# MLP down products: one two-by-two block of each taken with seven half products in place of eight

**Profile.** One profiled execution on the slowest core, in us unless ns is written; L12 is line 12 of the kernel. 1 busy time (PEld: TensorE's weight loads), 2 busy tenths in 40 slices (PEclk: granted clock), 3 DMA queues, 4 the chain that ended last, 5 costly groups with the idle time before them and its releaser, 6 DMA issues.

```text
span 1106.3 us, 13497 instructions
## 1 busy us (share of the span) xinstructions
PE 1098.5 (99%) x5131; PEld 913.3 (83%) x5131; DVE 806.6 (73%) x920; ACT 636.1 (58%) x787; POOL 150.0 (14%) x111
## 2 busy tenths in 40 slices
PE   9999999999999999999999999999999999999997
PEld 7788888888888888888888888888888888888886
DVE  5785768776678873778448569998467976899942
ACT  7656576655767653654587366654355655756431
POOL 1434600000344310000023000000005000000000
PEclk9999999999999999999999999999999999999999
DMA  9645444555455555655435446546555334654530
GB/s 355 247 172 183 144 161 162 200 190 190 186 195 190 190 195 185 229 200 197 183 115 195 166 179 258 188 156 229 193 188 208 122 145 171 225 174 180 191 145 38
DMA packets 30503, 205.16 MB, mean 185 GB/s; under 512 B 3624, under 2 KB 3792, under 8 KB 6768
## 3 DMA queue, kind: packets, MB, share of 16 engines
q1 hardware_dynamic: 28752, 198.75, 49.4%
q0 software_dynamic: 1696, 5.64, 1.6%
HBM read 203.33 MB, written 1.05 MB: 185 GB/s over the span
## 4 chain that ended last, share of the span: by engine, by line
PE 96%; DVE 2%; ACT 1%; issue 0%; DVEq 0%; ACTq 0%
PE ps L685 84%; PE ps L1139 3%; PE aux L757 3%; PE ps L1141 1%; PE ps L800 1%; PE aux L1006 1%; PE aux L1176 1%; PE aux L991 1%; PE ps L877 0%; PE aux L1163 0%; PE ps L793 0%; DVE Wl L1833 0%; ACT Wh L1303 0%; DVE prob L2050 0%; ACT bprob L1777 0%
## 5 line engine op out<-in xcount | busy, mean ns | idle before, releaser
L685 PE MATMUL ps<-Wh,xT 128*128 128x512 f32 x1792 | 560.1, 391 | 0.0
L1833 DVE TENSOR_TENSOR Wl<-raw,Wh 128x2048 fp32r<-128x2048 f32 x183 | 422.6, 2317 | 151.3 <-ACT Wh L1303 150.3
L1303 ACT ACTIVATE Wh<-raw 128x2048 fp32r<-128x2048 f32 x183 | 349.0, 1914 | 187.6 <-PE ps L685 187.5
L685 PEld LDWEIGHTS ps<-Wh,xT 128*128 128x128 f32 x1792 | 336.4, 188 | 69.9 <-issue 0.3
L685 PE MATMUL ps<-Wl,xT 128*128 128x512 f32 x896 | 348.6, 389 | 0.0
L685 PEld LDWEIGHTS ps<-Wl,xT 128*128 128x128 f32 x896 | 168.3, 188 | 34.1
L685 PE MATMUL ps<-Wh,hTh 128*128 128x512 f32 x256 | 99.7, 389 | 0.0
L685 PE MATMUL ps<-Wh,hTl 128*128 128x512 f32 x256 | 99.6, 389 | 0.0
L685 PE MATMUL ps<-Wl,hTh 128*128 128x512 f32 x256 | 99.6, 389 | 0.0
L2392 DVE STREAM_TRANSPOSE htmp<-held 32x512 f32<-32x512 f32 x128 | 90.0, 703 | 2.7
L637 POOL TENSOR_TENSOR sc<-sc,cst 128x1 f32<-128x1 f32 x8 | 4.5, 559 | 443.6 <-DVE sc L2352 443.6
(11 more groups left out here) (355 smaller groups left out, 1310.6 us busy)
## 6 DMA issues: line engine op xcount, KB each, us to landing
raw<-in_wstream SPq DMA_DIRECT2D x185, 1024.0 KB, 4.8
grow<-in_post_gains POOLq DMA_DIRECT2D x4, 512.0 KB, 6.2
grow<-in_b_gate POOLq DMA_DIRECT2D x6, 256.0 KB, 3.4
mrows<-in_mem SPq DMA_DIRECT2D x2, 512.0 KB, 5.3
raw<-in_wstream SPq DMA_DIRECT2D x2, 512.0 KB, 6.5
x<-in_x SPq DMA_DIRECT2D x1, 1024.0 KB, 13.5
out<-x SPq DMA_DIRECT2D x4, 256.0 KB, 2.0
rdm<-in_ret_decays POOLq DMA_DIRECT2D x1, 768.0 KB, 5.1
```

The source lines that it names most:

```text
L685: mm = nc.tensor.matmul(ps[2 * pair + t][:, :], a[:, kt, t * P:(t + 1) * P], w[:, slot, j, :], start=(first and j == 0 and q == 0), stop=( ...
L1303: nc.scalar.activation(split_view(Wh, g), weight_view(raw, g), ACT.Copy).then_inc(hi_ready, 1)
L1833: nc.vector.tensor_tensor(split_view(Wl, g), weight_view(raw, g), split_view(Wh, g).bitcast(F32), ALU.subtract).then_inc(lo_ready, 1)
```

**Timings so far.**

| | before |
|---|---|
| median of 3 runs, us | 1108.35 |
| lowest, highest, us | 1107.96, 1108.49 |
| span of the profiled execution, us | 1106.3 |
| its busy time, us: PE, PE weight load, DVE, ACT, GpSimd | 1098.5, 913.3, 806.6, 636.1, 150.0 |
| share of PE in the chain that ended last | 96% |
| granted TensorE clock, 40 slices | 9 tenths or more in all |
| mean rate of DMA, GB/s | 185 |

**Task.**

```python
def sq_relu_mlp(x, w_up, w_down):          # w_up 1024x4096, w_down 4096x1024
    h = jax.nn.relu(x @ w_up)
    return (h * h) @ w_down

for i in range(2):                          # retention, then moba_attention
    h = h + rms_norm(mixers[i](rms_norm(h, pre), w_in, w_out), post)
    h = h + rms_norm(sq_relu_mlp(rms_norm(h, mpre), w_up, w_down), mpost)
```

**Patch.** The first 8 of the 32 k tiles (two k groups q=0, 1) and both units are taken as a two-by-two block problem: blocks of 128 tokens by 512 k in `htmp` (a11, a12, a21, a22), blocks of 512 k by 512 columns in the weights. Winograd's form of Strassen's scheme uses seven half products (12 matmuls each, `Q1` to `Q7`) where there were eight. The order of the 15 steps in which they are mixed with q=2 to 7 of `down_0` and q=2, 3 of `down_1` is `FAST_ORDER`; the last four granules of `down_1` stay as they were. So the down products of an MLP take 372 matmuls where they took 384, and 19 granules are split where 16 were.

The sums of weight blocks are made by DMAs that add to the raw data already in the slot. The four sums of row blocks, `mixr`, are made by GpSimd from `htmp` once the first pair is turned; DVE turns the second pair into `htmp` only after them. ACT and DVE split `mixr` into `mixh` and `mixl`. Four products (`Q1`, `Q5`, `Q6`, `Q7`) end in auxiliary PSUM banks, are copied out by ACT, combined by GpSimd and added by DVE to the output banks; `Q2`, `Q3` and `Q4` are accumulated there by PE.

The loop of the load engine over the granules is written out, semaphores of the head norms are shared, and indices `G`, `GEND` become positions `P0`, `P1` throughout; these parts are left out here.

```diff
+AT = {what: k for k, what in enumerate(FAST_ORDER)}
+assert AT["Q5"] == AT["Q1"] + RING and AT["Q6"] == AT["Q5"] + RING and AT["Q4"] == AT["Q6"] + RING
+assert AT["Q7"] == AT["Q3"] + RING
+
+
...
+                for what in ("Q5", "Q6", "Q7", "Q4"):
+                    g = first + AT[what]
+                    pool.wait_ge(lo_ready, g + 1 - RING)
+                    pool.dma_start(raw[:, g % RING, :, :], wstream[SRC[g]], accum_op=ALU.add).then_inc(added[CHAIN[g]], 16)
+                wait_read(pool, f"fast{m}", FAST_BANK["Q1"])
+                wait_read(pool, f"fast{m}", FAST_BANK["Q6"])
+                nc.gpsimd.tensor_tensor(part6[:, :, :], part6[:, :, :], part1, ALU.subtract).then_inc(sem("fast_sum"), 1)
+                wait_read(pool, f"fast{m}", FAST_BANK["Q5"])
+                pool.wait_ge(sem("fast_sum"), 4 * m + 1)
+                nc.gpsimd.tensor_tensor(partu[:, :, :], part6[:, :, :], part5, ALU.add).then_inc(sem("fast_sum"), 1)
+                wait_read(pool, f"fast{m}", FAST_BANK["Q7"])
+                nc.gpsimd.tensor_tensor(part7[:, :, :], part7[:, :, :], part6[:, :, :], ALU.subtract).then_inc(sem("fast_sum"), 1)
+                pool.wait_ge(sem("fast_sum"), 4 * m + 3)
+                nc.gpsimd.tensor_tensor(part5, part5, part7[:, :, :], ALU.subtract).then_inc(sem("fast_sum"), 1)
+
             after_mix("p2", "x3", (1, reads("reto1", 1)))
+            fast_sums(0)
             after_mix("p3", "x4", (2, reads("down0_1", 1)))
-            pool.wait_ge(gran_used, G["moba0"])
+            pool.wait_ge(gran_used, P0["moba0"])
             pool.dma_start(btab[:, :, :, :], mobat).then_inc(sem("btab_in"), 16)
             for pr in (bprob, bprob2):
                 nc.gpsimd.memset(pr[:, :, 0, P:TOK], NEG).then_inc(sem("past_rows"), 1)
...
@@ -1204,6 +1298,52 @@
             product("reto0", (ryTh, ryTl), before={h: ret_half0(h) for h in range(4)})
             tile_by_tile(steps_of(["reto1"], (ryTh, ryTl)), {(1, 2): next_tile("x3T", x, rows_ready("x3"), 0)})
 
+            def fast_product(m, rows_ready_for):
+
+
+                units = f"down{m}_0", f"down{m}_1"
+                mixed = {"Q5": 0, "Q6": 1, "Q7": 2, "Q3": 3}
+                plain = {"Q1": (0, 0), "Q2": (1, 0), "Q4": (1, 1)}
+                onto = {"Q2": (0, 0), "Q4": (0, 1), "Q3": (1, 0)}
+                for k, what in enumerate(FAST_ORDER):
+                    g = P0[units[0]] + k
+                    if what in FAST_LOAD:
+                        if what in FAST_BANK:
+                            o = open_aux(f"fast{m}", FAST_BANK[what])[:, :]
+                        else:
+                            n, t = onto[what]
+                            o = bank(units[n], t)
+                        if what == "Q5":
+                            pe.wait_ge(sem("mix_low"), m + 1)
+                        wait_low_part(g)
+                        for j in range(4):
+                            if what in mixed:
+                                high, low = mixh[:, mixed[what], j, :], mixl[:, mixed[what], j, :]
+                            else:
+                                q, t = plain[what]
+                                rows = slice(t * P, (t + 1) * P)
+                                high, low = hTh[:, 4 * q + j, rows], hTl[:, 4 * q + j, rows]
+                            for i, (a, w) in enumerate(((high, Wh), (high, Wl), (low, Wh))):
+                                mm = nc.tensor.matmul(o, a, w[:, g % RING, j, :],
+                                                      start=(what in FAST_BANK and j == 0 and i == 0),
+                                                      stop=(what != "Q2" and j == 3 and i == 2))
+                        mm.then_inc(gran_used, 1)
+                        continue
+                    n, q = what
+                    rows_ready_for(q)()
+                    wait_low_part(g)
+                    for t in range(2):
+                        first = q == 2
+                        if first:
+                            bank_read(units[n])(t)
+                        mm = half_granule(g % RING, hTh, hTl, TILES[g], U[units[n]] % 2, t, first, (what, t) in (((0, 7), 0), ((1, 3), 1)))
+                        if what == (0, 7) and t == 0:
+                            mm.then_inc(half_done, 1)
+                    mm.then_inc(gran_used, 1)
+
+            def wait_low_part(g):
+                pe.wait_ge(lo_ready, g + 1)
+
             def mlp(m, xname, after):
 
                 begin([f"up{m}_0", f"up{m}_1"], f"{xname}T", x, rows_ready(xname))
...
+                fast_product(m, rows_ready_for)
+                before = {(0, 0): lambda: pe.wait_ge(sem("fast_add"), 4 * m + 2)}
...
+                        nc.scalar.activation(hTh[:, 8 * k + 4 * n:8 * k + 4 * n + 4, rows], htmp[:, 4 * n:4 * n + 4, rows], ACT.Copy)\
                             .then_inc(sem("h_hi"), 1)
 
+                n0 = f"down{m}_0"
+
+                def fast_part(what, dst):
+
+                    b = FAST_BANK[what]
+                    act.wait_ge(gran_used, P0[n0] + AT[what] + 1)
+                    if what in ("Q6", "Q7"):
+                        act.wait_ge(sem("h_low"), 8 * m + 8)
+                    o = aux[AUX[(f"fast{m}", b)][0]]
+                    free(nc.scalar.activation(dst, o[:, :].rearrange("p (k t) -> p k t", t=P), ACT.Copy), f"fast{m}", b)
+
+                parts = {"Q1": part1, "Q5": part5, "Q6": part6[:, :, :], "Q7": part7[:, :, :]}
                 for n in range(8):
                     up(n)
+                    if n == 7:
+                        split(P0[n0] + RING)
                     if n >= 3 and n % 2:
                         high_pair((n - 3) // 2)
                     squared_rows(n)
-                for g in range(G[f"down{m}_0"], GEND[f"down{m}_0"] - 1):
-                    split(g + RING)
-                    if g == G[f"down{m}_0"] + 3:
+                act.wait_ge(sem("mix_rows"), 3 * m + 3)
+                act.wait_ge(gran_used, P0[n0])
+                nc.scalar.activation(mixh[:, :, :, :], mixr[:, :, :, :], ACT.Copy).then_inc(sem("mix_high"), 1)
+                for k in range(1, len(FAST_ORDER)):
+                    if FAST_ORDER[k] in FAST_BANK:
+                        fast_part(FAST_ORDER[k], parts[FAST_ORDER[k]])
+                    elif k == 7:
                         high_pair(3)
-                down_squares(p, f"down{m}_0", 0)
-                split(GEND[f"down{m}_0"] - 1 + RING)
-                for g in range(G[f"down{m}_1"], GEND[f"down{m}_1"] - RING):
-                    split(g + RING)
+                    split(P0[n0] + k + RING)
+                act.wait_ge(sem("fast_add"), 4 * m + 3)
+                down_squares(p, n0, 0, (0,))
+                act.wait_ge(sem("fast_add"), 4 * m + 4)
...
@@ -2385,6 +2546,8 @@
                         dve.wait_ge(sem("h_rows"), 8 * m + 2 * k + 2)
                         if k:
                             dve.wait_ge(sem("h_low"), 8 * m + 2 * k)
+                        if k == 1:
+                            dve.wait_ge(sem("mix_rows"), 3 * m + 3)
                     src = held[:, k, :, :, :].rearrange("p t n (k j) -> p t (n k) j", j=P)
                     dst = htmp[:, :, :].rearrange("p k (t j) -> p t k j", j=P)
                     for ab in range(first, last):
@@ -2397,8 +2560,8 @@
 
                     for n in range(2):
                         dve.wait_ge(sem("h_hi"), 8 * m + 2 * k + n + 1)
-                        ks = slice(8 * k + 4 * n, 8 * k + 4 * n + 4)
-                        nc.vector.tensor_tensor(hTl[:, ks, :], htmp[:, 4 * n:4 * n + 4, :], f32(hTh)[:, ks, :], ALU.subtract)\
+                        ks, rows = slice(8 * k + 4 * n, 8 * k + 4 * n + 4), slice(0, P if k == n == 0 else TOK)
+                        nc.vector.tensor_tensor(hTl[:, ks, rows], htmp[:, 4 * n:4 * n + 4, rows], f32(hTh)[:, ks, rows], ALU.subtract)\
                             .then_inc(sem("h_low"), 1)
 
...
                     k, late = n // 2 - 1, n % 2
-                    split(G[f"up{m}_{n}"] + RING)
+                    split(P0[f"up{m}_{n}"] + RING)
                     turn_pair(k, 4 + 8 * late, 8 + 8 * late)
-                    split(GEND[f"up{m}_{n}"] - 1 + RING)
+                    split(P1[f"up{m}_{n}"] - 1 + RING)
                     if late:
+                        if n == 7:
+                            split(P0[f"down{m}_0"] + RING)
                         low_pair(k)
                         turn_pair(k + 1, 0, 4)
                     else:
                         turn_pair(k, 8, 12)
-                for g in range(G[f"down{m}_0"], GEND[f"down{m}_0"] - 1):
-                    split(g + RING)
-                    q = g - G[f"down{m}_0"]
-                    if q < 3:
-                        turn_pair(3, 4 * q + 4, 4 * q + 8)
-                    elif q == 3:
+                n0, n1 = f"down{m}_0", f"down{m}_1"
+
+                def add_part(name, t, part):
+
```

(119 more changed lines are left out.)

137 lines of the change are left out of this document (77 added, 60 removed).

**After the run.** New time over old: 1.0041, so close to no change.

The changed kernel takes 1112.34 us (median of 5 runs, 1111.16 to 1115.69) against 1108.2 us before (5 runs, 1107.96 to 1108.49): a ratio of 1.0041, 95% interval 1.003 to 1.0052. It is 4 us slower. The profiled execution has a span of 1109.7 us, 3.4 us above the 1106.3 us of the one before.

The account below looks back on a forecast made before the run. PE was taken to bound the kernel; 3.2 to 4 us late against 2.56 saved loses about 1.3 us per MLP, 2.7 in all, on 1108.2: 1111.0 us, range 1105.5 to 1117.0.

Parts of the forecast that it names:

- DVE would be late with a split: Down products, step (0,6): DVE finishes its split at 775.1 us, PE reaches it at 773.8, about 1.3 us late, or 0.7.
- wait 3 us for GpSimd's row sums: Before DVE turns the second pair: GpSimd's four sums take 7.2 us, ending near 696.5, so DVE waits 3 us.
- PE would lose 3.2 to 4 us at step (0,6): Down products of each MLP: DVE's late split and its new wait make PE late by 3.2 to 4 us.
- the time of a matmul: Down products in the profile before: 82.0 us for 384 matmuls, 0.2135 us each.
- the saving: Down products: 12 matmuls dropped an MLP save at most 2.56 us, 5.1 us for both, if PE never waits.
- should not bind: Adding DMAs for weight blocks: over 10 us each before their splits, so no delay expected, though no row prices them.
- the tail is unchanged: End of the kernel: claimed to stay as before, with no size given.

**Why the prediction was right, and where it was not.**

**The main cause.** The change drops 24 matmuls, worth 5.4 us, and loses 8.9 us of PE's time (profiled executions; the spans differ by 3.4 us). What loses it are GpSimd's sums, first the four of the row blocks, then the last two of the combination, with what they hold up on DVE and the slow adding loads that stand between the two. With all six cut to 128x16 elements the kernel took 1102.53 us, 5.6 under the kernel before, and PE did not wait in the MLPs. With the row sums alone cut it took 1104.31 us, with the last two alone 1106.48, against 1112.34 for the change in full; with all sums in full but plain loads in place of the adding ones it took 1106.8. The two savings of the sums, 8.0 and 5.9 us, add up to more than the 9.8 of both together, because both shorten the same wait of PE, the one for the added parts before the last four granules.

**That DVE would be late with a split: right in kind, its parts sized otherwise.** The prediction had DVE wait 3 us for GpSimd's row sums, 2.4 net, never made good. DVE did start the second pair 3.5 us later than before. Only 1.3 us of that is waiting. The rest is that DVE's own subtractions took 2.8 us longer beside GpSimd's (3.02 and 4.01 us, where the run with small row sums shows 2.36 and 1.84), less about half a us for the half operation that is gone.

**That PE would lose 3.2 to 4 us at step (0,6), the granule of k group 6 of `down_0`: too much.** It waited 1.0 us there. DVE's side of this step was right: the prediction has the split for (0,6) done between 777.0 and 777.8 us (773.8 and the 3.2 to 4), and PE went on with it at 778.15. PE's side was not: it was to be there at 773.8 and came at 777.2. The failed term is the time of a matmul: the prediction divided a stretch of 82.0 us by 384 matmuls, but that stretch, which ends where transposes of the next tile cut into the product, holds 360 of them. A matmul comes every 0.2267 us (163.25 us for 720 before the change), not 0.2135. So the saving is 2.72 us an MLP, not 2.56, and PE reaches (0,6) 2.6 us later than predicted by this alone (46.2 us after the start of the down products: six granules of 5.44 and five half products of 2.72), which gave DVE that much more time.

**That the adding loads, with over 10 us each before their splits, "should not bind": wrong.** They took 8.2 us in the median and 10.2 for the last of the first MLP, and ACT waited 4.2 us for that one with the copy of Q7 behind it. With plain loads in their place (5.0 us) the kernel took 1106.8 us. From 775 to 785 us the DMA engines were busy all the time, by stretch in the kernel after and then in the kernel before:

```profile
775.00:785.00 10.00, 9.01 (x40) 7.17 (x39) 8.50 (x4) 4.61 (x4) 4.57 (x2) 1.00 1.01 301
```

```profile
775.00:785.00 10.00, 10.00 (x45) 8.27 (x45) 5.31 (x3) 3.67 (x2) 0.00 (x0) 1.00 0.50 193
```

The share of DMA, the last number but one, is 1.01 against 0.50: half products take a granule each in half the time, and an adding load keeps the DMA engines busy longer than a plain one. That shows in GpSimd's queue (packets, MB, share of the 16 engines' span), in the changed kernel and then in the run with plain loads:

```profile
q0 software_dynamic: 2848, 14.03, 5.9%
q0 software_dynamic: 2848, 14.03, 3.7%
```

In the kernel before, without the eight loads, this queue has 1.6%. An estimate from these shares: the eight adding loads take 4.3% of 1109.7 us, 6.0 us of all 16 engines for each, and plain ones 2.1% of 1105.2 us, 2.9 us for each. The prediction had no row for this price and set only the load's time against the space before its split.

**The last wait, of PE for the added parts before the last four granules, was not in the prediction at all.** After Q7 the order leaves PE one granule and one half product, 8.2 us. In that time ACT copies Q7, GpSimd makes two sums and DVE adds two parts. GpSimd took 3.32 and 3.23 us for sums like the one before them, which it made in 1.29 us in the second MLP while DVE stood idle. PE waited 1.5 us in the first MLP and 1.8 in the second. This wait is reached by a chain of five links (DVE's split of Q6, the adding load, ACT, GpSimd, DVE). Three runs each shortened another link: with DVE earlier by small row sums the waits fell to 0.6 and 0.1 us, with plain loads to 0.1, and with the last two sums small they were gone.

**That the tail is unchanged: wrong in the second MLP.** After the wait of 1.8 us the granted clock fell to a mean of 0.68 for 5 us, and the last 96 matmuls took 23.7 us in place of 21.8.

So the total was forecast well, 1111.0 us against 1112.34, but in part by luck: a wait that was put too long made up for one that was left out and for a clock that was not thought of. That GpSimd's row sums make DVE late and that PE pays for it was foreseen, and the runs bear it out; how much, and where else, was not. That the sums are better made by DVE does not save the change: in that form (DVE pays 2.5 us in place of 4.1, and no split is late) it took 1109.31 us, because PE then waited 3.3 and 2.2 us for the added parts, behind the adding load. What remains open is why that load, issued 1.8 us earlier in the first MLP, landed at the same time; the full DMA engines suggest contention, but no run took the other loads away.

**What to carry to other kernels.**

Work moved from a full DVE to an idle GpSimd is not free for DVE when both read two operands from SBUF: price it as time taken from DVE as well, and as GpSimd's time beside DVE (here 1.7 to 3.3 us for a sum that takes 1.3 alone). Before a scheme with fewer matmuls, add up what PE's shorter steps demand of everything that feeds it, loads too: here a saving of 12 matmuls in 384 was lost on an engine and a queue that had no slack left. And follow a result that must come back to PE link by link (load, copy, sum, add) with each engine's order, not only the operands that go in.

**What the runs showed of the hardware.**

Of a GpSimd sum on SBUF and a two-operand DVE operation on SBUF, the one that came second was held for about the rest of the other, whatever its own size. A sum of 128x16 elements on GpSimd took 0.21 us alone and 2.15 us when it began 0.3 us after the start of a DVE subtraction that took 2.36; two DVE operations on 128x512 took 1.84 us without and 4.01 us with GpSimd's full sums beside them. The Trainium skill, "SBUF — State Buffer", section "SBUF: two separate sides", says that the port pair which the two engines share is an exclusive lock, held for the whole instruction, and names a DVE operation with two SBUF inputs among those that take it against a GpSimd operation that reads SBUF; by that rule a small sum waits as long as a large one, and these traces agree.

An adding load of 1 MB from GpSimd's queue landed after 8.2 us in the median, a plain one from the same queue after 5.0; by the estimate above it took the DMA engines about twice as long.

The granted clock fell once, behind a wait of PE of 1.8 us, about 18 us after another of 1.0 us. Behind waits of 1.0 and 1.5 us just as far apart, in the first MLP of the same profile, it did not, and neither did it behind waits of 3.3 and 2.2 us in the profile of the run with the sums on DVE. What sets the one case apart is open. In part it goes with the spread of the times: of the ten runs with the sums on DVE the fastest, 1107.05 us, has a mean clock of 1.0 and the three slowest, 1112.35 to 1112.4 us, have 0.995 to 0.997; but one of 1108.55 us has 0.997 too.
